# Computing the second block's modulation vector inside the short-convolution stage

## The edit

The first stage works out only the first block's vector. The second block's vector is worked out in the convolution's stage, by a new function that takes the place of `short_conv_l2`. It has no loops of the hardware: every step is written out, in all engines. Two weight pieces are loaded behind each block of the convolution from the third on (four before it), all in SyncE's queue, through six buffers. TensorE does sixteen pieces' products, then the first two sums of squares, then takes a piece and a sum of squares in turn. The sums of squares have two buffers of three banks, where they had two of four.

```diff
+def short_conv_l2_modulation(nc, name, k, x_t, conv_w, out_t, cond, mod_w, mod_b, mod_out):
+    PADC = CTX + 2
+    LEN = PADC + SEQ + 2
+    PIECES = [(a, min(BANK, T1 - a)) for a in range(0, T1, BANK)]
+    NORM = 2 * H2
+    GROUP = 4 * BANK
+    N_G = NMOD // GROUP
+    N_W = N_G * KD
+    R = 6
+    HELD = 2 * KD
+    with Phase(nc, name) as ph:
...
+        c_in = ph.sb("c_in", [P, KD])
+        c_act = ph.sb("c_act", [P, KD, 32])
+        w_buf = [ph.sb(f"w{i}", [P, GROUP]) for i in range(R)]
+        bias = ph.sb("bias", [P, N_G, BANK])
+        rows = ph.sb("rows", [P, N_G, BANK])
+        sums = ph.ps("sums", [P, 2, 3 * BANK])
+        acc = ph.ps("acc", [P, 2, BANK])
...
+        with nc.Block() as block:
+            @block.sync
+            def _(sp):
+                def load_x(j):
+                    if j >= 2:
+                        sp.wait_ge(y_done, j - 1)
+                    block_rows = x_t[j * P:(j + 1) * P, :]
+                    sp.dma_start(x[:, j % 2, 1:1 + CTX], block_rows[:, 0:CTX]).then_inc(x_in[j % 2], 16)
+                    sp.dma_start(x[:, j % 2, PADC + 1:PADC + 1 + SEQ], block_rows[:, CTX:T1]).then_inc(x_in[j % 2], 16)
+
+                def load_w(u):
+                    if u >= R:
+                        sp.wait_ge(w_used, u - R + 1)
+                    sp.dma_start(w_buf[u % R][:, :], mod_w[u % KD * P:(u % KD + 1) * P, u // KD * GROUP:(u // KD + 1) * GROUP]).then_inc(w_in[u % R], 16)
+                sp.wait_ge(padded, 1)
+                load_x(0)
+                sp.dma_start(c_in[:, :], columns(cond), allow_slow_non_contiguous=True).then_inc(cond_in, 16)
+                for i in range(3):
+                    sp.dma_start(w[:, i, :], columns(conv_w[i]), allow_slow_non_contiguous=True).then_inc(taps_in, 16)
+                load_x(1)
+                for q in range(4):
+                    sp.dma_start(bias[32 * q:32 * q + 1, :, :], mod_b.rearrange("(g q c) -> q g c", q=4, c=BANK)[q:q + 1]).then_inc(cond_in, 16)
+                for u in range(4):
+                    load_w(u)
+                for j in range(2, NCB):
+                    load_x(j)
+                    load_w(2 * j)
+                    load_w(2 * j + 1)
+                for j in range(NORM):
+                    sp.wait_ge(unit_done, j + 1)
+                    sp.dma_start(out_t[j * P:(j + 1) * P, :], act_all[:, j, :]).then_inc(stored, 16)
+                sp.dma_start(out_t[NORM * P:NCB * P, :].rearrange("(c p) t -> p c t", p=P), act_all[:, NORM:NCB, :]).then_inc(stored, 16)
+                sp.wait_ge(acc_free, N_G)
+                for q in range(4):
+                    sp.dma_start(mod_out[0:1, :].rearrange("a (g q c) -> q a g c", q=4, c=BANK)[q], rows[32 * q:32 * q + 1, :, :]).then_inc(mod_stored, 16)
+                sp.wait_ge(stored, 16 * (NORM + 1))
+                sp.wait_ge(mod_stored, 64)
+            @block.vector
+            def _(dve):
+                for half in range(2):
+                    dve.memset(x[:, half, :], 0.0)
+                dve.memset(eps[:, :], EPS)
+                dve.memset(c_act[:, :, :], 0.0)
+                dve.memset(bias[:, :, :], 0.0)
+                dve.drain().then_inc(padded, 1)
+                dve.wait_ge(taps_in, 48)
+                dve.wait_ge(cond_in, 80)
+
+                def conv(j):
+                    half, n = j % 2, LEN - 2
+                    out = y[:, half, 1:1 + n]
+                    dve.wait_ge(x_in[half], 32 * (j // 2 + 1))
+                    if j >= 2:
+                        dve.wait_ge(silu_done, j - 1)
+                    dve.tensor_scalar(out, x[:, half, 0:n], w[:, 0, j:j + 1], None, ALU.mult)
+                    dve.drain()
+                    dve.scalar_tensor_tensor(out, x[:, half, 1:1 + n], w[:, 1, j:j + 1], out, ALU.mult, ALU.add)
+                    dve.drain()
+                    dve.scalar_tensor_tensor(out, x[:, half, 2:2 + n], w[:, 2, j:j + 1], out, ALU.mult, ALU.add).then_inc(y_done, 1)
+
+                def add_bias(g):
+                    dve.wait_ge(acc_ready, g + 1)
+                    dve.tensor_tensor(rows[:, g, :], acc[:, g % 2, :], bias[:, g, :], ALU.add).then_inc(acc_free, 1)
+
+                def scale_unit(j):
+                    dve.wait_ge(root_done, j + 1)
+                    dve.scalar_tensor_tensor(act_all[:, j, :], act_all[:, j, :], float(P) ** -0.5 if j < H2 else 1.0, sq[:, j, :],
+                                             ALU.mult, ALU.mult).then_inc(unit_done, 1)
+                for j in range(NCB):
+                    conv(j)
+                    if j == 8:
+                        add_bias(0)
+                add_bias(1)
+                for j in range(NORM):
+                    scale_unit(j)
+                add_bias(2)
+            @block.scalar
+            def _(act):
+                act.wait_ge(cond_in, 80)
+                act.wait_ge(padded, 1)
+                act.activation(c_act[:, :, 0], c_in[:, :], ACT.Silu).then_inc(cond_done, 1)
+                for j in range(NCB):
+                    act.wait_ge(y_done, j + 1)
+                    act.activation(act_all[:, j, 0:CTX], y[:, j % 2, 1:1 + CTX], ACT.Silu)
+                    act.activation(act_all[:, j, CTX:T1], y[:, j % 2, PADC + 1:PADC + 1 + SEQ], ACT.Silu).then_inc(silu_done, 1)
+                for j in range(NORM):
+                    act.wait_ge(sums_ready, j + 1)
+                    act.activation(sq[:, j, :], sums[:, j % 2, 0:T1], ACT.Ln, bias=eps[:, 0:1]).then_inc(log_done, 1)
+                for j in range(NORM):
+                    act.wait_ge(log_done, j + 1)
+                    act.activation(sq[:, j, :], sq[:, j, :], ACT.Exp, scale=-0.5).then_inc(root_done, 1)
+            @block.gpsimd
+            def _(pool):
+                for j in range(NORM):
+                    pool.wait_ge(silu_done, j + 1)
+                    pool.tensor_tensor(sq[:, j, :], act_all[:, j, :], act_all[:, j, :], ALU.mult).then_inc(sq_done, 1)
+            @block.tensor
+            def _(pe):
+                def modulate(u):
+                    g, kk = u // KD, u % KD
+                    if kk == 0 and g >= 2:
+                        pe.wait_ge(acc_free, g - 1)
+                    pe.wait_ge(w_in[u % R], 16 * (u // R + 1))
+                    for q in range(4):
+                        last = pe.matmul(acc[32 * q:32 * q + 32, g % 2, :], c_act[:, kk, :], w_buf[u % R][:, q * BANK:(q + 1) * BANK],
+                                         start=(kk == 0), stop=(kk == KD - 1))
+                    last.then_inc(w_used, 1)
+                    if kk == KD - 1:
+                        pe.wait_ge(w_used, u + 1)
+                        pe.sem_inc(acc_ready, 1)
+
+                def square_sums(j):
+                    pe.wait_ge(sq_done, j + 1)
+                    if j >= 2:
+                        pe.wait_ge(log_done, j - 1)
+                    for a, m in PIECES:
+                        last = pe.matmul(sums[:, j % 2, a:a + m], k.ones[:, :], sq[:, j, a:a + m], start=True, stop=True)
+                    last.then_inc(sums_ready, 1)
+                pe.wait_ge(cond_done, 1)
+                for u in range(HELD):
+                    modulate(u)
+                square_sums(0)
+                square_sums(1)
+                for u in range(HELD, N_W):
+                    modulate(u)
+                    if 2 + u - HELD < NORM:
+                        square_sums(2 + u - HELD)
@@ in build @@
-        modulations(nc, "mod", [([a["c"][0], a["c_ctx"]], a["w_mod"][0], a["b_mod"][0], s["mod1"]),
-                                ([a["c_2"][0]], a["w_mod_2"][0], a["b_mod_2"][0], s["mod2"])])
+        modulations(nc, "mod", [([a["c"][0], a["c_ctx"]], a["w_mod"][0], a["b_mod"][0], s["mod1"])])
...
-        short_conv_l2(nc, "conv", k, s["g_raw_t"], a["conv_w"][0], s["g_t"])
+        short_conv_l2_modulation(nc, "conv", k, s["g_raw_t"], a["conv_w"][0], s["g_t"],
+                                 a["c_2"][0], a["w_mod_2"][0], a["b_mod_2"][0], s["mod2"])
```

More of the change, by code:

```diff
@@ L527 @@
 GQ = H2 * P
[L530 to L651, removed]
@@ L4209, in _ @@
                 dve.drain().then_inc(done, 1)
+def short_conv_l2_modulation(nc, name, k, x_t, conv_w, out_t, cond, mod_w, mod_b, mod_out):
[9 more added lines that the diff above has]
+    with Phase(nc, name) as ph:
+        w = ph.sb("w", [P, 3, NCB])
+        x = ph.sb("x", [P, 2, LEN])
+        y = ph.sb("y", [P, 2, LEN])
+        act_all = ph.sb("act_all", [P, NCB, T1])
+        sq = ph.sb("sq", [P, NORM, T1])
+        eps = ph.sb("eps", [P, 1])
+        c_in = ph.sb("c_in", [P, KD])
[5 more added lines that the diff above has]
+        acc = ph.ps("acc", [P, 2, BANK])
+        taps_in = ph.sem("taps_in")
+        x_in = [ph.sem("x_in0"), ph.sem("x_in1")]
+        padded = ph.sem("padded")
+        y_done = ph.sem("y_done")
+        silu_done = ph.sem("silu_done")
+        sq_done = ph.sem("sq_done")
+        sums_ready = ph.sem("sums_ready")
+        log_done = ph.sem("log_done")
```

(12 more changed lines are left out.)

## What the kernel has to compute

```python
# second block; the first has the same with c and c_ctx
mod = jax.nn.silu(c) @ w_mod[l] + b_mod[l]
sh1, sc1, g1, sh2, sc2, g2 = jnp.split(mod, 6, axis=-1)
...
# first block
def short_conv(x, w):
    L = x.shape[1]
    p = CONV_K // 2
    xp = jnp.pad(x, ((0, 0), (p, p), (0, 0)))
    return jax.nn.silu(sum(xp[:, i:i + L] * w[i] for i in range(CONV_K)))
...
q, k, v = jnp.split(short_conv(qkv, conv_w), [GDN_QK, 2 * GDN_QK], axis=-1)
q = l2_normalize(q) * GDN_DK ** -0.5
k = l2_normalize(k)
```

## Baseline

| what | us |
|---|---|
| time, median of three runs (range) | 4951.02 (4940.85 to 4959.04) |
| profiled execution: its own time, its span | 4954.11, 4952.5 |
| TensorE busy, share of the span | 3868.3 (78%) |
| VectorE busy, share | 2688.3 (54%) |
| ScalarE busy, share | 1892.6 (38%) |
| GpSimd busy, share | 811.0 (16%) |
| DMA, mean over the span | 173 GB/s |
| first stage: first product, last sum | 30.69, 140.49 |
| first instruction of the stage behind it | 145.91 |
| convolution's stage: first load issued, first load of the next stage | 886.03, 1016.48 |

### Profiler output for the unedited kernel

How to read it: one execution, slowest core, us unless ns; L and a number is a source line. 1 busy time by engine, 2 the same in 40 slices (tenths; PEclk the granted TensorE clock), 3 DMA queues, 4 the chain that set the end, 5 groups by cost and what they waited for, 6 DMA issues and landing times. The chain is left out here.

```text
span 4952.5 us, 54170 instructions
## 1 busy us (share of the span) xinstructions
PE 3868.3 (78%) x19458; PEld 3068.1 (62%) x19458; DVE 2688.3 (54%) x2965; ACT 1892.6 (38%) x2141; POOL 811.0 (16%) x716
## 2 busy tenths in 40 slices
PE   5799989258886829999489999796186784999963
PEld 0588756158885618887377777455055673877752
DVE  0321077644334478888533433359733445988855
ACT  0211045444333227777322232241043123777742
POOL 0000020223321201122300000123043001211102
PEclk7799999679998859999779999898588896999986
DMA  8522150241213249999732221231212455999974
GB/s 365 177 87 73 63 195 10 73 153 48 70 38 130 102 153 348 378 376 378 262 98 90 76 75 67 101 119 66 91 57 77 167 141 191 392 392 392 392 280 185
DMA packets 470289, 857.58 MB, mean 173 GB/s; under 512 B 58128, under 2 KB 167632, under 8 KB 463960
## 3 DMA queue, kind: packets, MB, share of 16 engines
q1 hardware_dynamic: 432648, 738.89, 42.4%
q0 software_dynamic: 28432, 98.37, 5.6%
q10 hardware_dynamic: 9024, 17.83, 1.0%
HBM read 708.58 MB, written 141.70 MB: 172 GB/s over the span
## 5 line engine op out<-in xcount | busy, mean ns | idle before, releaser
L1672 DVE TENSOR_TENSOR exp_w_rest<-exp_raw,exp_w_top 128x2048 fp32r<-128x2048 f32 x384 | 873.0, 2288 | 200.1 <-ACT exp_w_top L1579 194.3
L1579 ACT CAST exp_w_top<-exp_raw 128x2048 fp32r<-128x2048 f32 x384 | 734.8, 1914 | 336.6 <-DMA exp_raw<-in_w_gate 102.0
L1482 PE MATMUL exp_up<-exp_w_top,exp_xt_top 128*128 128x512 f32 x1024 | 407.0, 397 | 4.1 <-issue 2.9
L1484 PE MATMUL exp_up<-exp_w_top,exp_xt_rest 128*128 128x512 f32 x1024 | 404.8, 395 | 0.0
L1483 PE MATMUL exp_up<-exp_w_rest,exp_xt_top 128*128 128x512 f32 x1024 | 404.7, 395 | 0.0
L3359 PE MATMUL proj_acc<-proj_h_top,proj_w_top 128*128 128x512 f32 x800 | 323.5, 404 | 5.8 <-PE proj_acc L3361 5.8
L3361 PE MATMUL proj_acc<-proj_h_top,proj_w_rest 128*128 128x512 f32 x800 | 312.8, 391 | 0.0
L3360 PE MATMUL proj_acc<-proj_h_rest,proj_w_top 128*128 128x512 f32 x800 | 312.7, 391 | 0.0
L1482 PEld LDWEIGHTS exp_up<-exp_w_top,exp_xt_top 128*128 128x128 f32 x1024 | 195.1, 191 | 48.2 <-issue 5.6
L1484 PEld LDWEIGHTS exp_up<-exp_w_top,exp_xt_rest 128*128 128x128 f32 x1024 | 194.7, 190 | 43.7
L1483 PEld LDWEIGHTS exp_up<-exp_w_rest,exp_xt_top 128*128 128x128 f32 x1024 | 194.9, 190 | 42.7
(11 more groups left out here) (551 smaller groups left out, 8925.4 us busy)
## 6 DMA issues: line engine op xcount, KB each, us to landing
exp_raw<-in_moe_w SPq DMA_DIRECT2D x192, 1024.0 KB
exp_raw<-in_w_gate SPq DMA_DIRECT2D x64, 1024.0 KB
exp_raw<-in_w_up SPq DMA_DIRECT2D x64, 1024.0 KB
exp_raw<-in_w_down SPq DMA_DIRECT2D x64, 1024.0 KB
mod_w<-in_w_mod SPq DMA_DIRECT2D x48, 1024.0 KB, 17.9
proj_raw<-in_w_in SPq DMA_DIRECT2D x39, 1024.0 KB, 5.4
exp2x_raw<-in_moe_w SPq DMA_DIRECT2D x18, 1024.0 KB
scratch_rows<-exp_y POOLq DMA_DIRECT2D x32, 512.0 KB, 6.5
```

What stands on the lines that cost most here:

```text
L1482: pe.matmul(out, l_top, w_top[s][:, cs], start=(kk == 0), stop=False)
L1484: last = pe.matmul(out, l_rest, w_top[s][:, cs], start=False, stop=(kk == n_k - 1))
L1579: act.copy(w_top[slot(at, u, Q)][:, :], raw[slot(at, u, R)][:, :]).then_inc(top_done, 1)
L1672: dve.tensor_tensor(w_rest[s][:, :], raw[slot(at, u, R)][:, :], w_top[s][:, :].bitcast(F32), ALU.subtract).then_inc(rest_done, 1)
```

## Timing with the edit

The kernel now needs 0.7% less time.

The changed kernel takes 4916.36 us, the median of six runs (4907.54 to 4919.64), against 4953.29 us for the kernel before, six runs again (4937.55 to 4959.04). The ratio is 0.993, with a 95% interval from 0.9911 to 0.9948. By the medians the kernel is faster by 36.9 us. The profiled execution has a span of 4916.9 us.

What follows compares the result with a forecast made beforehand. The first stage was taken as bound by its weight stream, the convolution's taps by the DMA queue once pieces joined. 57 us taken away and 18 given back make 39 less, forecast 4912 us, range 4893 to 4931.

Steps and rivals of the forecast that it cites:

- The first stage, 57 us less: First stage, bound by its weight stream: 24 pieces fewer take away 59 us, stores behind the last sum cost 2.
- The taps end 16 us later, at the queue's pace of 6.7 us a block: Convolution's taps: two pieces and a block cost the queue 6.7 us, VectorE needed about 5.6; last tap 16 us later.
- Six products between the sums, 5 us: Convolution's Ln stretch: six pieces' products of 1.1 to 1.9 us each stand between the sums, adding 5 us.
- Table loads gone from Exp's loop, stores bound in their place, 4 us less: Convolution's last stretch: written out, table loads go, but 7.8 MB of stores bind at about 20 us; 4 us less.
- 1 us for the vector's stores: Convolution's stage: the four stores of the new vector add 1 us.
- The stage as a whole, 18 us more: Convolution's stage: its terms for taps, Ln, the last stretch and the vector's stores together make it 18 us longer.
- The strongest way to the other side: Convolution's taps: blocks queued behind pieces serialize with VectorE, 134 us instead of 67; kernel about 4963 us; no own chance.

## Afterwards

### Why the prediction was right

The main cause: the first stage goes at the pace of its weight stream, with the DMA engines busy 0.98 of it and TensorE waiting for each piece, so the second block's 24 pieces of 1 MiB cost their full time there, 2.45 us each. In the convolution's stage the DMA engines were busy only 0.33 of the taps' stretch, so more than half of the same stream's time fits beside work that VectorE does anyway. The start of the kernel became 57.0 us shorter, the convolution's stage 16.7 us longer, and 40.5 us was the lead at that stage's end. The 16.7 us are two things: against the same stage written out without the modulation, the modulation costs 25.5 us, and writing the stage out gives back 8.8. So some 31.5 us of the lead come from the move and 9 from the writing out. The whole kernel went from 4953.29 to 4916.36 us, 36.9 us less, where 39 were forecast.

The terms of the sum, one by one:

- **The first stage, 57 us less.** Measured 57.0: the last sum came 59.7 us earlier, and the eight stores behind it, where four had been left, gave back 2.7 us. In the kernel before, the second block's pieces alone took 58.4 us, from the first block's last sum at 82.12 us to its own at 140.49; 59 were forecast. Both were on the path, as said.
- **The taps end 16 us later, at the queue's pace of 6.7 us a block.** Measured 18.9 us later with the longer front (8.0 and 10.9 us), at 6.64 us a block. That the queue sets it was shown, not only argued. With half of the pieces left out the taps took 68.9 us instead of 79.5. With GpSimd's squares taken out of the way, VectorE had 13 us less to do, and the last tap started 91.7 us after the stage's start instead of 91.9. And with the first tap moved 3.9 us earlier the last moved by 0.5 us, so that part of the longer front is not a separate loss. In the change itself the queue had no free moment from 846 to 918 us, at 417 GB/s. The step was right and its size 2.9 us too small.
- **Six products between the sums, 5 us.** The forecast gave six products 1.1 to 1.9 us each, which makes 6.6 us or more, and put down 5 without saying where the rest went. Measured were 4.1 us against the kernel before, and 5.4 against the convolution written out without modulation. The trace has five products between the sums, 5.5 us together; the sixth had run during the taps, since only its sum had to wait for Ln. The cost was seen rightly, the count was one too high. With all products put ahead of the sums the stage got 3.4 us shorter; Ln went at 2.15 us each instead of 3.34.
- **Table loads gone from Exp's loop, stores bound in their place, 4 us less, and 1 us for the vector's stores.** Together 3 us less were forecast, and 6.4 us less measured. The step was right and its size too small. With only the writing out done, and the modulation back in the first stage, this stretch took 25.6 us where it had taken 32.7, and the whole kernel 4945.75 us (ratio 0.999, interval 0.9978 to 1.0001), so writing out alone is worth about 9 us in the stage and hardly shows in the whole. The forecast counted Exp's loop alone; writing out also took 3.0 us off the taps, where VectorE's gaps between its operations got shorter, and 1.2 off Ln, and put 2.5 on the front.
- **The stage as a whole, 18 us more.** Measured 16.7. That it came so close is in part luck: the taps cost 2.9 us more than forecast, Ln 0.9 less, and the last stretch 3.4 less, and these errors cancel.
- **The strongest way to the other side, 134 us for the taps because blocks wait behind pieces one after another.** It did not happen: the taps took 79.5 us, VectorE waited 13.5 us for blocks in all, and its taps ran while the next pieces came. With four buffers for the blocks the taps ran no faster (76.4 us from the first to the last, against 76.5).

The forecast of 4912 us is 4 us under the median of 4916.36. Of the lead of 40.5 us some 5 were missing at the end of the profiled execution, spread over stages whose code is the same. Executions of one and the same kernel differ by more than that: the kernel before ran from 4937.55 to 4959.04 us, and among the runs with this change the start of the convolution's stage differed by 4.7 us behind the same code. Whether the 5 us belong to the change stays open.

The Trainium skill has two rules that bear on this. Its page "DMA: Bandwidth & Descriptors", section "Where 436 GB/s comes from", gives a ceiling of 435 GB/s for the paths into the on-chip memory and has loads from HBM bound at about 358 GB/s, which it gets by halving one memory stack's figure between two cores. This program ran on one core, and the trace shows 413 GB/s in the first stage and 417 in the taps, both from HBM, so here the lower figure did not bind, and the measurement decides. The Trainium skill's page "ScalarE: Activation LUTs", section "What ACT_TABLE_LOAD costs", has 1283 ns for the load itself; the trace agrees, with 1.28 us for each.

### What to carry to other kernels

A load that has a stage for itself costs its full time; price its new place by bytes, as the round's bytes over the rate that the old stage shows, and compare with what the host stage's slowest engine needs for a round. Where the queue comes out longer, look for fewer bytes and not for less work on the engines: here half of the pieces took 10.6 us off the taps, while 13 us less work for VectorE moved the last tap by 0.2 us, and a start 3.9 us earlier moved it by 0.5. And work that is put between the steps of a chain, such as products between sums that another engine waits for, costs its time there even though its own input has long been loaded.

### What the runs showed of the hardware

In the kernel before, ScalarE loaded its activation table in every round of its hardware loops, although the function stayed the same: eight loads of 1.28 us for eight Exps, and likewise six in SiLU's loop and four in Ln's. This is Exp's line in the kernel before (durations are least, median and greatest ns, then the first and the last start):

```profile
L632 ACT ACT_TABLE_LOAD  x8: 1283/1283/1283, 983.8 to 1001.8; - x8
L632 ACT ACTIVATE conv_sq<-conv_sq x8: 1269/1270/1270, 985.1 to 1003.1; - x8
```

Written out, one load served all eight (9.39 us for the eight Exps together). With only the writing out done, the last stretch gained 7.1 us, less than the 9.0 us of the seven loads that went, while the DMA share of the stretch went from 0.59 to 0.76: the stores took over.

And where GpSimd's square and VectorE's operation on two tensors met, the one that started second took longer. VectorE's first operation here started just ahead of the square and took 1.55 us, as it does with GpSimd idle. The square, which started beside it, took 3.67 us, where eight squares with VectorE idle took 18.26 us, 2.28 each. VectorE's next operation started beside the square and took 3.45 us:

```profile
886.19 1.55 DVE L4188 SCALAR_TENSOR_TENSOR conv_y<-conv_x,conv_w,conv_y 128x1282 f32<-128x1282 f32 x1
886.26 3.67 POOL L4229 TENSOR_TENSOR conv_sq<-conv_act_all 128x1280 f32<-128x1280 f32 x1 [4.45 <-ACT conv_act_all L4217]
...
887.82 3.45 DVE L4190 SCALAR_TENSOR_TENSOR conv_y<-conv_x,conv_w,conv_y 128x1282 f32<-128x1282 f32 x1
```

It cost next to nothing here: with the squares put behind the last SiLU, VectorE was busy 49.09 us instead of 62.02, and the last tap started 91.7 us after the stage's first instruction instead of 91.9, because the queue was the slower of the two.
